# A fused two-layer transformer kernel on one core: two weight-block sums per column pair made by GpSimd instead of VectorE

### What does this kernel compute?

```python
# h: 256 x 2048 (normalised), w_up: 2048 x 8192, w_down: 8192 x 2048
f = relu(h @ w_up) ** 2
x = x + f @ w_down
```

### Which lines change?

Line 3444's instruction moves from DVE's order of work into POOL's, at the same places in the item order: POOL's list becomes position 7 (DMA), 11 (sum), 12 (DMA), 15 (sum) in each pair. POOL waits, ahead of each sum, until the low part of the item that held slot 3 before is made; the additions, their operands and the counting on `w_summed` stay. The method `add_rows` and its two calls go, with the drain that it had ahead of the sum.

```diff
             def add(self, e):
                 for p in range(2):
-                    for pos in (7, 12):
+                    for pos in (7, 11, 12, 15):
                         k, s = p * self.EACH + pos, self.SLOT[pos]
                         e.wait_ge(lo_ready, (self.before[k] + 1) * 2)
+                        if pos in (11, 15):
+                            e.tensor_tensor(self.raw[s], self.raw[s], self.raw[self.SLOT[4 if pos == 11 else 9]],
+                                            ALU.add).then_inc(w_summed, 1)
+                            continue
                         if pos == 12:
                             e.wait_ge(w_summed, self.summed(p, 1))
                         e.dma_start(self.raw[s], self.w[self.source(p, *self.BY_DMA[self.PAIR[pos][0]])],
...
-            def add_rows(self, e, pos, other):
-
-                e.drain()
-                dve_.tensor_tensor(self.raw[3], self.raw[3], self.raw[self.SLOT[other]], ALU.add).then_inc(w_summed, 1)
...
-                    if pos == 7:
-                        self.add_rows(e, 7, 4)
-                    if pos == 11:
-                        self.add_rows(e, 11, 9)
```

### What does the profiler show before the change?

How to read it: one execution, slowest core, us unless ns; L and a number is a source line. 1 busy time by engine, 2 the same in 40 slices (tenths; PEclk the granted TensorE clock), 3 DMA queues, 4 the chain that set the end, 5 groups by cost and what they waited for, 6 DMA issues and landing times.

```text
span 2745.0 us, 37540 instructions
## 1 busy us (share of the span) xinstructions
PE 2729.0 (99%) x15034; PEld 2313.0 (84%) x15034; DVE 1792.9 (65%) x2431; ACT 1371.7 (50%) x1994; POOL 61.2 (2%) x107
## 2 busy tenths in 40 slices
PE   9999999999999999999999999999999999999998
PEld 7888888888888888888888888888888888888887
DVE  5666676666665566656656687566656666666667
ACT  5455555654443444455654466545444444444444
POOL 1001000000000000000100000000000000000000
PEclk9999999999999999999999999999999999999999
DMA  9545455455555655456664445447555566555664
GB/s 333 192 155 203 174 178 184 157 197 186 194 165 191 215 188 195 158 194 214 238 246 153 148 160 181 139 155 269 183 186 191 192 199 219 202 193 184 210 220 152
DMA packets 79303, 527.91 MB, mean 192 GB/s; under 512 B 9752, under 2 KB 9984, under 8 KB 24096
## 3 DMA queue, kind: packets, MB, share of 16 engines
q1 hardware_dynamic: 70976, 485.64, 50.9%
q0 software_dynamic: 8160, 39.95, 4.8%
HBM read 517.13 MB, written 12.35 MB: 193 GB/s over the span
## 4 chain that ended last, share of the span: by engine, by line
PE 95%; DVE 2%; ACT 1%; DMA 1%; issue 0%; DVEq 0%; SPq 0%; ACTq 0%
PE wk L434 15%; PE acc L335 15%; PE acc L336 15%; PE acc L341 15%; PE wk L442 8%; PE acc L434 5%; PE wk L3484 3%; PE wk L3483 3%; PE wk L3488 3%; PE acc L442 3%; PE wk L996 1%; PE acc L3484 1%; PE acc L3483 1%; PE acc L3488 1%; PE wk L966 1%; DMA p<-in_x 1%
## 5 line engine op out<-in xcount | busy, mean ns | idle before, releaser
L234 DVE TENSOR_TENSOR w_lo<-w_raw,w_hi 128x1024 fp32r<-128x1024 f32 (+1 forms) x842 | 943.2, 1162 | 609.7 <-ACT w_hi L228 607.6
L228 ACT ACTIVATE w_hi<-w_raw 128x1024 fp32r<-128x1024 f32 (+1 forms) x842 | 805.6, 1005 | 880.5 <-PE acc L341 450.2
L335 PE MATMUL acc<-w_hi,h 128*128 128x512 f32 x1112 | 447.7, 403 | 1.7 <-ACT p L455 1.3
L434 PE MATMUL wk<-h,w_hi 128*128 128x512 f32 x1824 | 444.8, 391 | 0.0
L336 PE MATMUL acc<-w_hi,h 128*128 128x512 f32 x1112 | 434.3, 391 | 0.0
L434 PEld LDWEIGHTS wk<-h,w_hi 128*128 128x128 f32 x1824 | 335.1, 188 | 64.9
L341 PE MATMUL acc<-w_lo,h 128*128 128x512 f32 x1112 | 298.4, 390 | 0.0
L335 PEld LDWEIGHTS acc<-w_hi,h 128*128 128x128 f32 x1112 | 208.9, 188 | 46.1 <-ACT w_hi L228 1.8
L341 PEld LDWEIGHTS acc<-w_lo,h 128*128 128x128 f32 x1112 | 208.3, 188 | 45.3 <-DVE w_lo L234 1.7
L442 PEld LDWEIGHTS wk<-h,w_lo 128*128 128x128 f32 x1824 | 238.3, 191 | 9.2
L442 PE MATMUL wk<-h,w_lo 128*128 128x256 f32 x1824 | 246.0, 283 | 0.0
(11 more groups left out here) (537 smaller groups left out, 3391.1 us busy)
## 6 DMA issues: line engine op xcount, KB each, us to landing
w_raw<-in_w_up_a SPq DMA_DIRECT2D x76, 1024.0 KB, 4.9
w_raw<-in_w_up_b SPq DMA_DIRECT2D x72, 1024.0 KB, 4.9
w_raw<-in_w_win SPq DMA_DIRECT2D x59, 1024.0 KB, 5.0
w_raw<-in_w_merge SPq DMA_DIRECT2D x32, 1024.0 KB, 5.0
w_raw<-in_w_win2g SPq DMA_DIRECT2D x24, 1024.0 KB, 4.9
w_raw<-in_w_down_a SPq DMA_DIRECT2D x22, 1024.0 KB, 5.0
w_raw<-in_w_down_b SPq DMA_DIRECT2D x22, 1024.0 KB, 5.0
w_raw<-in_w_down_a SPq DMA_DIRECT2D x24, 768.0 KB, 4.3
```

Source lines behind the costliest of these rows:

```text
L228: act_.activation(w_hi[:, s % SPL, a:b], w_raw[:, s % RAW, a:b], ACT.Copy).then_inc(hi_ready, 1)
L234: dve_.tensor_tensor(w_lo[:, s % SPL, a:b], w_raw[:, s % RAW, a:b], w_hi[:, s % SPL, a:b].bitcast(F32), ALU.subtract).then_inc(lo_ready, 1)
L335: pe_.matmul(o, self.tile(hi, kt, t), wh, start=kt == 0, stop=False)
L434: pe_.matmul(self.sets[n % 2][m][:, 0:2 * S], w_hi[:, s, c:c + P], h[:, kt0 + k, :, :].rearrange("p a b -> p (a b)"), start=kt0 + k == 0, ...
```

### What were the times without the change?

| What | Value |
|---|---|
| Median of 3 runs | 2747.07 us (2746.81 to 2747.56) |
| The profiled execution | 2746.78 us, of which its span is 2745.0 us |
| Mean granted TensorE clock | 0.999 |
| PE busy | 2729.0 us, 99% of the span |
| DVE busy | 1792.9 us, 65% |
| ACT busy | 1371.7 us, 50% |
| POOL busy | 61.2 us, 2% (107 instructions) |

### What was expected?

PE, busy for 99% of the span, was taken as the bound. Eight sums on POOL, each making PE wait 1.3 us, add 10.4 us to 2747.1, giving 2757.5 us in a range of 2750.5 to 2762.5.

### What happened to the run time?

New time over old: 1.0023, so close to no change.

| | before | after |
|---|---|---|
| Median of 10 runs | 2747.14 us | 2754.01 us |
| Lowest to highest | 2746.42 to 2748.29 us | 2753.44 to 2755.70 us |
| Ratio after / before | | 1.0023, 95% interval 1.0015 to 1.0032 |
| Profiled execution, span | 2746.78 us, 2745.0 us | 2754.10 us, 2752.2 us |
| DVE busy, POOL busy | 1792.9 us, 61.2 us | 1785.5 us, 98.3 us |

The kernel became 6.9 us slower, 0.25%. The forecast was 2757.5 us in a range of 2750.5 to 2762.5.

What follows compares the result with a forecast made beforehand.

Steps and rivals of the forecast that it cites:

- What bounds the kernel: PE is busy throughout the stretches holding the sums; DVE's freed eight times 2.29 us is worth nothing.
- The length of the sum: Each sum on POOL takes 4.6 us, between bounds of 2.29 and 6.9 us.
- The hold: DVE's low parts 8 and 12 are held until POOL's sum is over; chance 0.63.
- The size of the hold: Low parts 8 and 12 come 1.9 us later; PE waits 1.3 us a sum, eight times, 10.4 us.
- The signs: Low parts 8 and 12 start when POOL ends; PE gaps of about 1.3 us ahead of line 3488 there.
- the first rival: POOL and DVE read side by side; only low part 16 is late, +4.0 us, 2751.1 us; chance 0.24.
- The release of SP: Second sum ends 2.5 us later, delaying position 14's load; low part 16 0.9 or 1.1 us late, covered by position 12.
- No hindrance: Rival: POOL and DVE read side by side, only the late release through SP costs, 4.0 us; chance 0.24.
- POOL fast enough: Rival: a sum of up to 2.8 us fits DVE's gap and hinders nothing, 2747.1 us; chance 0.05.
- the slow sum: Rival: a sum of 6.9 us with a hold costs 3.6 us a sum, 28.8 us, 2775.9 us; chance 0.06.
- a change that does not do what it says: Rival: sums off the path, POOL's wait comes out earlier than in DVE's order; 2747 us, chance 0.02.
- Other waits: POOL's DMA for P7 goes out about 2.5 us later; P6, P7 and Q4 keep 4 to 8 us of cover, costing nothing.

Runs made afterwards that it cites:

- no_sums: Kernel before with the sums for P6 and Q4 left out on every engine, only the counting kept: 2747.12 us, stage 495.4 us as before.
- beside_two: Kernel before, both sums on DVE, plus a two-input scratch addition on POOL behind each sum: 2751.05 us, +3.9 us to before.
- split_one: Changed kernel with each pair's first sum on POOL in two halves, one behind low part 8, and the second back on DVE: 2747.28 us, 0.0 to before.
- late_release: Kernel before, both sums on DVE, with SP also waiting for low part 12 before loading position 14: 2753.28 us; stage +6.3 us.
- mid_low: Changed kernel with only each pair's first sum on POOL, whole, started after ACT's high part 8, mid low part 8: 2770.17 us, +22.9 us to before.

### Why was the prediction right, and where it was off?

*What bounds the kernel* held: PE's stretches are full, and `no_sums` shows that DVE's time is worth nothing there.

*The length of the sum:* 4.6 us taken, 4.61 measured. The 4497 ns of the Trainium skill (GPSIMD Engine Reference, Performance versus the Vector engine) are 2.5% less than that.

*The hold* was the choice that no row of the trace before could make; it was taken at a chance of 0.63 and came true. It is shown by `beside_two`, in which only GpSimd's work was added, and by `split_one`, in which only its place was changed. The rule of the Trainium skill (SBUF — State Buffer, Who interferes with whom) agrees in its parts: two-input DVE instructions stand behind GpSimd instructions that read (2.36 became 3.49, 2.62 and 3.84 us) and not behind one that only writes (2.36). The other note of the Trainium skill (Advanced Engine Details and Errata, VectorE Performance Modes) does not cover what happened here; it is the note of one section, and the prediction was wrong to take it for all that its page names.

*The size of the hold* is the term that was off: 1.3 us a sum in the text, 0.83 measured, 10.4 us against 6.6. Two hand-overs made most of it. "I take 0.3 us behind low parts 7 and 11": POOL's sum started 0.09 us behind the low part (2250.13 + 2.36 = 2252.49, 2252.58); the 0.31 had been read from a DMA. And "+ 0.1 for the hand-over" with a whole low part after it: the held half ended 1.08 us after POOL (2255.57 + 2.70 = 2258.27, against 2257.19), less than its usual 1.22, as if its beginning had been done before the hold. That makes 0.2 and 0.24 us a sum, eight times 0.44 = 3.5 of the 3.8 us too many. Both errors went the same way. A slack of 0.6 us under a hold of 1.5 makes small errors large: what is left is the difference.

*The signs.* The prediction expected low parts 8 and 12 to start when POOL ends, and PE's gap to be 1.3 us. In the record they start on time and last longer, and the gap is 0.85 us; it is in the positions named, so that "if they start on time" was no sign of the first rival.

*The release of SP.* "2.5 us later": 2.3 measured (the sum ends 4.70 us behind low part 11, before 2.39). Its price on its own, 4.0 us in the first rival, was not seen, as forecast, since the gap at position 12 covers it; the arithmetic behind it was tested by `late_release`, 6.4 against 6.3. The ninth wait, of 0.19 us, is what the cover left open.

*The rivals.* No hindrance falls with DVE's 3.84 us; POOL fast enough and the slow sum fall with 4.61 us, and that of a change that does not do what it says falls too: POOL's first sum starts behind the same low part as DVE's did. *Other waits* came at nothing: POOL's DMA for P7 went out at 2257.75, and no wait for it is in the table.

### What carries over to other kernels?

Before a piece of work is moved to GpSimd, look at what VectorE does in the time that it will take there: the VectorE instructions here, with two inputs in SBUF, stood until GpSimd's reading instruction was over, so the price was about the length of GpSimd's instruction beyond VectorE's gap, less the slack of what VectorE makes next (4.61 us in a gap of 2.99 us, with 0.6 of slack, is 1.0; a held half ends 0.14 us sooner behind the hold than its own length, and 0.83 was measured). VectorE's busy share says nothing about that, and freed VectorE time is worth nothing where PE never waits for it. If the work has to go there, cut it into pieces that fit the gaps, and put the longer ones against items with slack: the first sum of the four pairs cost 3.3 us whole and nothing in two halves.

### What did the runs show that was not expected?

*The clock behind a gap.* In `mid_low` PE stood for 3.9 us once in each pair. In the first pair the granted clock stayed at 1.00; in the second it fell to half, that is from the 2.4 to the 1.2 GHz level, while PE still stood, and came back some 6 us after PE went on. The stretches of that pair (start:end, length, PE, PEld, DVE, ACT, POOL, clock, DMA share, GB/s):

```profile
2340.00:2350.00 10.00, 7.22 (x32) 5.63 (x31) 6.92 (x3) 4.02 (x4) 4.57 (x1) 0.98 0.00 0
2350.00:2356.00 6.00, 5.34 (x13) 4.19 (x14) 2.87 (x3) 0.00 (x0) 0.86 (x1) 0.50 0.75 153
2356.00:2370.00 14.00, 14.00 (x62) 11.56 (x61) 10.07 (x8) 7.82 (x8) 0.00 (x0) 0.99 0.52 157
```

ACT's wait behind that position was 9.79 us against 7.21 in the first pair, so the lower clock cost 2.6 us beside the gap. Four gaps as in the first pair (7.21 - 3.43 = 3.8 us each) make 15.1 of the 21.5 us. The remaining 6.4 are the lower clock's: the clock was below 1.00 behind the gaps of the third and fourth pair too (0.68 from 2620 to 2624, 0.83 from 2712 to 2720), ACT's waits there were 8.52 and 9.74 us, and 2.6 + 1.3 + 2.5 = 6.4. Why the first pair was spared was not tried. Behind the changed kernel's gaps of 0.85 us the clock stayed at 1.00.

*A two-input instruction with one tile.* POOL's addition of 1024 columns took 1.89 us where both inputs were the same tile, and 2.39 us with two different blocks. No run separates the cause.

*A held instruction starts in the record at its usual time.* DVE's idle time in front of it is no longer by the hold (3.08 us at low part 8, as in `no_sums` with no GpSimd beside it); the hold shows as a longer instruction (2.70 in place of 1.22 us), in the maximum of a line's durations and not in its waits.
